# A replicated input loaded by four transfers of 32 partitions, in place of one transfer with a stride-zero dimension of 4 outermost

## The diff under test

Each half of `b` is read by four transfers, one for each step s, each of the same 32 rows of 8 KB from HBM into 32 partitions. Before, one transfer did it, whose source had a dimension of size 4 and stride zero outermost. The bytes, the place in SP's list and the waits ahead are the same; the semaphore now counts 4 x 16 for a half, and POOL waits for that.

```diff
             def load_b(half):
-                of = bass.AP(b_in.tensor, half * 2 * H * HALF * 2 * NS,
-                             [[0, STEP], [HALF * 2 * NS, 2 * H], [1, HALF * 2 * NS]])
-                sp.dma_start(b_half[:].rearrange("p r i s -> p (r i s)"), of).then_inc(b_half_in, 16)
+
+                for s in range(STEP):
+                    of = bass.AP(b_in.tensor, half * 2 * H * HALF * 2 * NS, [[HALF * 2 * NS, 2 * H], [1, HALF * 2 * NS]])
+                    sp.dma_start(b_half[2 * H * s:2 * H * (s + 1)].rearrange("p r i s -> p (r i s)"), of
+                                 ).then_inc(b_half_in, 16)
...
-                pool.wait_ge(b_half_in, 16 * (n // 2 + 1))
+                pool.wait_ge(b_half_in, 16 * STEP * (n // 2 + 1))
```

## The program it belongs to

```python
lam, dt  ->  ab = exp(lam * dt)                      # complex, 64 groups x 64 states
f        =   (ab - 1) / lam                          # complex
bb       =   f[..., None] * b                        # complex product; b: 64 groups x 64 states x 16 channels
bu       =   einsum('blgh,gph->blgp', u, bb)         # inputs to the states
x_t      =   ab * x_(t-1) + bu_t                     # associative scan over time
y        =   Re(c x) + d * u;  y = gelu(y);  GLU     # then w_out, feed-forward, final norm
```

## Baseline

| | us |
|---|---|
| time, median of 3 runs | 692.2 (689.6 to 693.26) |
| profiled execution: span of the slowest core (core 7) | 688.8 |
| span of the other cores in it | 683.8 to 687.2 |
| busy on core 7: PE / DVE / POOL / ACT | 464.9 / 182.3 / 138.9 / 108.3 |

### Profiler output for the unedited kernel

One profiled execution on the slowest core, in us unless ns is written; L12 is line 12 of the kernel. 1 busy time (PEld: TensorE's weight loads), 2 busy tenths in 40 slices (PEclk: granted clock), 3 DMA queues, 4 the chain that ended last, 5 costly groups with the idle time before them and its releaser, 6 DMA issues.

```text
span 688.8 us, 8305 instructions; the slowest of 8 cores (683.8 to 688.8 us)
## 1 busy us (share of the span) xinstructions
PE 464.9 (68%) x3610; PEld 241.6 (35%) x3610; DVE 182.3 (26%) x276; ACT 108.3 (16%) x189; POOL 138.9 (20%) x142
## 2 busy tenths in 40 slices
PE   3997856669748888866656665665666766655665
PEld 2897855559735556221212211121221200000000
DVE  3973790599995440100000000000000000000000
ACT  4832370323401431200000000000000000000001
POOL 5881760796671110000000000000000000000000
PEclk9999958697987996875565555555555555555555
DMA  8976935979529999999999999999999999999995
GB/s 239 324 161 104 319 97 98 338 262 322 215 67 331 335 336 351 342 327 333 344 345 344 338 334 342 350 343 340 331 344 349 338 347 322 347 344 345 343 325 196
DMA packets 35588, 205.10 MB, mean 298 GB/s; under 512 B 3865, under 2 KB 10329, under 8 KB 11872
## 3 DMA queue, kind: packets, MB, share of 16 engines
q1 hardware_dynamic: 34640, 203.38, 89.8%
q10 hardware_dynamic: 688, 0.62, 0.5%
q0 software_dynamic: 224, 0.57, 0.3%
HBM read 203.58 MB, written 0.98 MB: 297 GB/s over the span
## 4 chain that ended last, share of the span: by engine, by line
DMA 57%; PE 10%; ACT 1%; DVE 1%; issue 1%; POOL 0%; SPq 0%; DVEq 0%; ACTq 0%
DMA ring<-stream 57%; PE ps L1159 10%; DVE kk L855 1%; PE ps L1162 0%; POOL w_lo L456 0%; ACT L828 0%; ACT vtok L624 0%; ACT w_hi L624 0%; ACT ptc L624 0%; SPq L369 0%; ACT pr L714 0%; DVE lg L855 0%; ACT junk L825 0%; DVE nmax L1021 0%; ACT pt L624 0%
## 5 line engine op out<-in xcount | busy, mean ns | idle before, releaser
L1159 PE MATMUL ps<-ring,h_t 128*32 128x256 f32 x1408 | 158.0, 598 | 96.6 <-DMA ring<-stream 95.5
L1159 PEld LDWEIGHTS ps<-ring,h_t 128*32 128x32 f32 x1408 | 51.4, 152 | 196.9 <-DMA ring<-stream 138.9
L1159 PE MATMUL ps<-ring,ff_t 128*32 128x512 f32 (+1 forms) x360 | 81.9, 1005 | 50.9 <-DMA ring<-stream 50.9
L1159 PE MATMUL ps<-h_parts,w_hi 128*128 128x256 f32 x512 | 75.9, 306 | 22.2 <-ACT w_hi L624 17.6
L1159 PEld LDWEIGHTS ps<-h_parts,w_hi 128*128 128x128 f32 x512 | 71.1, 212 | 24.5 <-issue 17.9
L855 DVE TENSOR_TENSOR ff<-ps,sg 128x128 f32<-128x128 f32 x11 | 3.2, 291 | 256.4 <-ACT sg L844 256.4
L855 DVE TENSOR_TENSOR w_lo<-ring,w_hi 128x1024 fp32r<-128x1024 f32 x31 | 46.4, 1505 | 45.5 <-ACT w_hi L624 45.3
L1159 PEld LDWEIGHTS ps<-ring,ff_t 128*32 128x32 f32 x360 | 9.4, 138 | 123.3 <-DMA ring<-stream 93.3
L624 ACT ACTIVATE w_hi<-ring 128x1024 fp32r<-128x1024 f32 x40 | 41.3, 1050 | 65.3 <-DMA ring<-stream 43.4
L844 ACT ACTIVATE sg<-ps 128x128 f32<-128x128 f32 x11 | 3.1, 277 | 252.5 <-PE ps L1159 252.5
L1159 PE MATMUL ps<-h_parts,w_lo 128*128 128x256 f32 x256 | 38.6, 297 | 0.2 <-DVE w_lo L855 0.2
(11 more groups left out here) (211 smaller groups left out, 406.6 us busy)
## 6 DMA issues: line engine op xcount, KB each, us to landing
ring<-stream SPq DMA_DIRECT2D x183, 1024.0 KB, 32.7
ring<-stream SPq DMA_DIRECT2D x6, 512.0 KB, 12.8
xt<-xt SPq DMA_DIRECT2D x4, 512.0 KB, 11.2
b_half<-b SPq DMA_DIRECT2D x2, 1024.0 KB
f_half<-f_turn SPq DMA_DIRECT2D x16, 128.0 KB, 8.4
bias_copies<-bias_sb ACTq DMA_DIRECT2D x1, 576.0 KB, 8.2
c_sb<-c SPq DMA_DIRECT2D x1, 512.0 KB, 14.0
bt<-bias_copies SPq DMA_DIRECT2D x4, 128.0 KB, 13.1
```

The lines of the kernel that those rows point to most:

```text
L1159: return nc.tensor.matmul(o, a, b, start=start, stop=stop)
```

## On the chip

Run time went down by 3.3%.

The changed kernel takes 668.45 us in the median of 4 runs (666.51 to 670.08), the kernel before beside it 691.93: 0.9665 of it, 95% interval 0.9634 to 0.9696. That is 23.5 us less; 20 were forecast. The result lies at the fast end of the forecast's 668 to 681, not at the 672 named as likeliest.

A forecast was written before the change was run, and what follows sets the result against it. The DMA weight stream bounds the end, held back early by DVE's restart at 126.8. POOL, ACT and PE come 20.9, 19.5 and 20 us earlier, so 20 off 688.8, plus 3.4 from span to median, gives 672; range 664 to 686.

The forecast's parts named there:

- What bounds the kernel, and that the gain passes to the end one for one: DMA streams weights at a fixed rate from 210 on; an earlier restart of the stream moves the end by as much.
- Four engines, from a share of a quarter: DMA shares of 0.25 and 0.28 mean `b_half` is carried by four of 16 engines, at 17.5 GB/s each.
- That SP is held up because a queue is full: SP needed 19.67 us to issue `f_half`'s eight transfers because a full queue kept it from handing over more work.
- Both with start and end: 18: Second `b_half` issue to POOL's third block: 2 for start and end, 5 load, 11 `f_half`; 18 us instead of 31.8.
- The first half: 7.1 us: POOL's first block starts 7.1 us earlier: 6.1 from `f_half`'s issue to POOL, 1 from `f_turn` landing sooner.
- The tile behind it: 21.5 us after the issue of b: Weight tile vc0 reaches ACT 21.5 us after the second `b_half` issue, not 33.9; 19.5 earlier in all, at 106.
- PE next, at 106.8: PE's block of `states` ends at 106.8, 20 before it now goes on, making PE the next late engine.
- The 3.4 us between span and time: The profiled span, 688.8, lies 3.4 under the runs' median, 692.2; carried over, it turns 668.8 into 672.
- The issues lie under the data: Six more issues on SP per half, 1.8 us, are hidden under data that earlier transfers still move.
- `f_half` at its own pace: Rival, chance 0.11: `f_half`'s small packets from one HBM place are slow by themselves, still 19.1 us; time 685.5.
- Slower: Rival, chance 0.06: the four transfers run one after another through the same few engines; time 704.
- no change: Rival, chance 0.09: four transfers overlap on few engines, still 15 us, or another wait stands at the same place; 692.

## Afterwards

### Why the prediction was right, point by point

*What bounds the kernel, and that the gain passes to the end one for one.* Right. `kk` moved by 23.3 us on core 7, its end by 22.5, and the 80.3 to 80.9 us from the third block to `kk` hold in all profiles. From `kk` to the end of the span it is 484.6 to 486.8 us (means) in ten of the profiles, whatever the kernel, and 492.1 to 493.1 in the four of the call in which the kernel before took 697.9. One sentence of this part was wrong: an engine does compute in these waits. PE is busy for 6.00 of the 6 us from 103 to 109 and until 113.86; only POOL, DVE and ACT stand idle there.

*Four engines, from a share of a quarter.* Right, and shown by changing the number: 0.28 for a dimension of 4, 0.12 for 2, and without it a share of 1.05 in four transfers and of 0.92 and 0.97 in one, with the count of packets in flight to match.

*That SP is held up because a queue is full.* The runs agree: behind a load confined by a 4, the eight issues of `f_half` took 18.0 us in the mean over the cores, behind a 2 they took 33.2, and in the changed kernel 3.8 to 4.1 (3.9 to 7.1 in its second run). That it is a full queue which holds SP is inferred from this. What the queue counts, and how much it holds, was not tested.

*The load: 5 us.* 4.5, at 234 GB/s. *`f_half`: 11 us.* At the 110 GB/s of 90 to 97 its 1.05 MB take 9.5. *Both with start and end: 18.* 17.05. The two loads were a little faster than forecast; what is left for the start and the end is 17.05 - 4.5 - 9.5 = 3.0, not the 2 that I had put down without a row to show it.

*The first half: 7.1 us.* Too small: 9.8 on core 7. Two terms of it were mis-sized. `f_half` was issued 2.5 us earlier (50.93 against 53.42), beyond the 0 to 2 that I gave `f_turn`; `f_turn` landed in 5.9 us, not in the 8.4 I had taken. And from the issue to the first block it was 11.9, not 13. POOL's two blocks then took 1.1 us longer than before, so the second b was issued 8.7 us earlier (83.05 against 91.76), not 9.8.

*The tile behind it: 21.5 us after the issue of b.* 19.1 (102.15 - 83.05). With the 8.7 of the second issue that is 23.5 in place of 19.5. *PE next, at 106.8.* Its block ended at 104.9 and it goes on without idling; POOL, ACT and PE again come out close together, at 23.5, 23.5 and 22.1 us. So the forecast of 20 is 3.5 short. On the way of the tile, which ends DVE's wait, 1.6 us come from the first half (8.7 against 7.1) and 2.4 from the tile's own term (19.1 against 21.5); on POOL's way 1.6 and 1.0. PE did not set DVE's restart: DVE goes on at 103.34, before PE's block ends.

*The 3.4 us between span and time.* In all runs of these calls a time lies 1.8 us above the same run's slowest span (1.75 to 1.88). The rest of the 3.4 is that the profiled execution of the kernel before was one of its faster ones. The forecast does not hang on it, since 692 - 20 is 672 too.

*The issues lie under the data.* The runs agree: with eight issues instead of four the loss of 3.3 to 3.6 us in the step is the 3.4 between 7.9 and 4.5 us of data, without them. With one issue and 128 different rows the step is 1.6 us shorter (15.2 against 16.8); three issues less and 1.8 us less of data would each account for that, and the runs do not part them.

*The signs.* SP's issues of `f_half` in 3.77 and 3.84 us (4 to 8 forecast), POOL's two waits together 15.9 (22; the first of them is the one put down to `issue`), the third block at 100.1 (103), `kk` at 180.6 (184): all a little earlier than written.

*The rivals.* `f_half` at its own pace fell as a size, since 19.1 us became 11.9; its second half was right in one thing, that it stays the larger of the two loads. "Slower" and "no change" assumed that a transfer of 32 partitions runs on few engines; it runs on all. The other branch of "no change", another wait at the same place, falls with `kk`, which moved by 23.3 us. The Trainium skill's rule against cutting a transfer ("DMA: Bandwidth & Descriptors", section "Rules for kernel authors") is about transfers that already use all engines, and there the runs agree: four transfers gain nothing over one of 128 different rows, 0.9683 against 0.9685. Its rule on a small outermost dimension is the one that this kernel had broken.

### What to carry to other kernels

Read the DMA share of stretches in which one transfer moves alone: a share near c/16 for a source with a stride-zero dimension of size c outermost, shown here for 4 and 2, says that few engines carry it, and what is queued behind it waits, SP's own list included. A replicated load was better cut into as many transfers with the row dimension outermost, or replicated in HBM; cut into two that each kept a small dimension it was worse. A transfer that is off the chain by its data can still sit on it by the queue, so look at how long its successors' issues take before calling it hidden.

### What the runs showed of the hardware

At a full DMA share the rate still fell with the number of partitions, and so of rows, in a transfer: 389 GB/s for 128, 234 for 32, 133 for 16 (157 and 174 for `f_half`), all in rows of 8 KB. The Trainium skill has this in "SBUF — State Buffer", section "Door 1: The DMA port swizzle": a transfer reaches 4, 8 or 16 of the memory's ports with 16, 32 or 128 partitions, for some 109, 218 and 436 GB/s. The trace agrees in order and roughly in size; where 133 to 174 stand above 109 and 234 above 218, the measurement counts. Several transfers to different partitions were in flight here at once, and no run has a single one into 16 or 32 by itself. Packets of 512 B into 16 partitions came to 110. And a confined load costs more than its data: with a dimension of 2 in place of 4, the eight issues behind the second half went from 18.0 to 33.2 us in the mean over the cores, and the kernel from 693.9 to 709.7.
